# Expert rows 0 and 1 placed between two output halves, with head 0's and head 1's searches rearranged

**Profile.** How to read it: one execution, slowest core, us unless ns; L and a number is a source line. 1 busy time by engine, 2 the same in 40 slices (tenths; PEclk the granted TensorE clock), 3 DMA queues, 4 the chain that set the end, 5 groups by cost and what they waited for, 6 DMA issues and landing times.

```text
span 1267.0 us, 14106 instructions
## 1 busy us (share of the span) xinstructions
PE 1140.1 (90%) x4824; PEld 696.8 (55%) x4824; DVE 865.2 (68%) x2320; ACT 311.8 (25%) x1005; POOL 331.8 (26%) x285
## 2 busy tenths in 40 slices
PE   9999999989999999999999899999777777777777
PEld 6866658767856678786656454554232323323322
DVE  2758735566445787863897777777778777777665
ACT  0125300244111232421232222232222222222222
POOL 0000000000011000000444544545644544454430
PEclk9999999999999999999999999999999999999999
DMA  8851256833145566454999999999999999999995
GB/s 337 312 202 67 100 199 253 309 112 133 67 199 196 208 216 227 191 194 173 373 377 423 423 424 423 423 423 424 424 423 424 423 423 424 423 423 423 423 424 215
DMA packets 54022, 389.10 MB, mean 307 GB/s; under 512 B 8088, under 2 KB 9624, under 8 KB 14784
## 3 DMA queue, kind: packets, MB, share of 16 engines
q0 software_dynamic: 37792, 269.63, 51.4%
q1 hardware_dynamic: 16160, 118.59, 24.6%
HBM read 387.12 MB, written 1.07 MB: 306 GB/s over the span
## 4 chain that ended last, share of the span: by engine, by line
PE 52%; DMA 34%; DVE 10%; ACT 2%; issue 1%; POOL 0%; SPq 0%; DVEq 0%; ACTq 0%
PE bank L566 15%; PE bank L560 13%; DMA wring<-peer_uv_in,arena 11%; DMA arena<-peer_uv_in,arena 9%; PE bank L1153 9%; DMA const<-peer_uv_in,arena 8%; DMA hT<-peer_uv_in,arena 5%; PE bank L1048 2%; PE bank L595 2%; PE bank L968 2%; DVE arena L1644 1%; PE bank L641 1%; DVE arena L1652 1%; PE bank L627 1%; PE bank L791 1%
## 5 line engine op out<-in xcount | busy, mean ns | idle before, releaser
L1153 PE MATMUL bank<-arena 128*128 128x512 f32 x424 | 202.6, 609 | 40.9 <-ACT arena L1609 40.8
L1153 PE MATMUL bank<-wring,arena 128*128 128x512 f32 x376 | 179.1, 610 | 38.8 <-ACT arena L1609 38.8
L566 PE MATMUL bank<-hT,wring 128*128 128x256 f32 (+1 forms) x896 | 172.5, 351 | 1.0 <-ACT arena L1393 1.0
L2442 POOL TENSOR_TENSOR small<-small,const 128x1 f32<-128x1 f32 (+3 forms) x18 | 16.7, 927 | 566.8 <-DVEq L1656 260.1
L2371 DVE CUSTOM_DVE_ANT_0 arena<-arena 128x1024 f32<-128x1024 f32 x106 | 129.3, 1223 | 50.8 <-DMA arena<-peer_uv_in,arena 50.6
L566 PEld LDWEIGHTS bank<-hT,wring 128*128 128x128 f32 x896 | 150.2, 190 | 24.3 <-issue 8.4
L1153 PEld LDWEIGHTS bank<-arena 128*128 128x128 f32 x424 | 78.2, 194 | 150.4 <-issue 80.8
L2481 POOL DMA_INDIRECT arena<-peer_uv_in,arena x104 | 124.8, 1200 | 132.9 <-PE bank L1153 110.8
L2371 DVE CUSTOM_DVE_ANT_0 wring<-wring,arena 128x1024 f32<-128x1024 f32 x94 | 114.7, 1221 | 44.0 <-DMA wring<-peer_uv_in,arena 43.8
L2481 POOL DMA_INDIRECT wring<-peer_uv_in,arena x94 | 113.9, 1211 | 110.1 <-PE bank L1153 98.8
L1153 PEld LDWEIGHTS bank<-wring,arena 128*128 128x128 f32 x376 | 68.3, 191 | 134.7 <-issue 69.9
(11 more groups left out here) (250 smaller groups left out, 1526.7 us busy)
## 6 DMA issues: line engine op xcount, KB each, us to landing
wring<-w_in SPq DMA_DIRECT2D x22, 2048.0 KB, 8.2
wring<-ada_in SPq DMA_DIRECT2D x12, 2048.0 KB, 9.2
wring<-wo_in SPq DMA_DIRECT2D x5, 2048.0 KB, 7.9
wring<-br_in SPq DMA_DIRECT2D x2, 2048.0 KB, 9.3
arena<-pq_in SPq DMA_DIRECT2D x2, 2048.0 KB, 9.8
wring<-w1b_in SPq DMA_DIRECT2D x2, 1120.0 KB, 8.8
const<-const_in SPq DMA_DIRECT2D x1, 2188.5 KB, 17.8
arena<-cmp_in SPq DMA_DIRECT2D x2, 1024.0 KB, 10.9
```

Source lines behind the costliest of these rows:

```text
L566: ins = pe.matmul(bank[:, at:at + n_tok], w[:, k, col:col + P], rhs[:, k, :], start=(k == 0), stop=(k == KC - 1))
L1153: ins = pe.matmul(sums_of[half][:, :], diag[:, at % NDIAG, :], v_row[slot_of[at]][:, half * 512:(half + 1) * 512], start=(n == 0), stop=(n ...
```

**Old kernel.**

| what | value |
|---|---|
| time, median of 3 (lowest to highest) | 1267.8 us (1267.05 to 1268.56) |
| profiled execution: its time, its span | 1268.92 us, 1267.0 us |
| PE, DVE, ACT, POOL busy | 90%, 68%, 25%, 26% |
| mean traffic, read from memory | 306 GB/s, 387.12 MB |
| GB/s of slices 18 to 22 (of 40, each 31.7 us; slice 21 starts at 633.5 us, counted from 1) | 194, 173, 373, 377, 423 |
| granted TensorE clock, mean | 0.99 |
| one dot of a row (DVE, line 2371, 128 x 1024) | 1223 ns |

**Reference program.**

```python
def block(xb):                                   # 128 tokens; 256 tokens are two blocks
    q = (xb @ w_query).reshape(128, 8, 2, 128)
    s = jnp.einsum('mhpd,hpnd->mhpn', q, sub_keys)
    s1, i1 = lax.top_k(s[:, :, 0], 16)
    s2, i2 = lax.top_k(s[:, :, 1], 16)
    cand = (s1[..., :, None] + s2[..., None, :]).reshape(128, 8, 256)
    cidx = (i1[..., :, None] * 128 + i2[..., None, :]).reshape(128, 8, 256)
    top, pos = lax.top_k(cand, 16)
    idx = jnp.take_along_axis(cidx, pos, axis=-1)
    g = jax.nn.softmax(top, axis=-1)
    act = jax.nn.gelu(jnp.einsum('mhkd,md->mhk', expert_u[idx], xb))
    w = g * act
    return jnp.einsum('mhk,mhkd->md', w, expert_v[idx])
x = x + g2 * peer(modulate(x))                   # x of the mixer: x + g1 * (merged @ w_out)
```

**Patch.** Rows 0 and 1 are multiplied after the first output half of tile 1 and ahead of its second half. The three buffers that the second half frees are used from row 8 on; row 7 takes the buffer of row 0. For head 0 the weights need only values, so its second eight positions are found and decoded after the weights of rows 0 and 1; tile 1's residual additions on VectorE follow them, the second behind row 5. Head 1's queries and scores stand behind row 3 (before: row 1), its search behind rows 9 and 11 in two lumps (before: spread from row 5 to row 9). Heads 2 and 3 of tile 0 are scored one by one, behind rows 7 and 17, and not together behind row 9. Later query pieces move by a few rows.

```diff
-        new_slots = {0: [LAST_EARLY, ONCE, 0, BRANCH_SLOT, GATES_SLOT] + slots_in(("wo2", 0, 0)) + [5] + slots_in(("wo2", 0, 1)),
+        new_slots = {0: [LAST_EARLY, ONCE, 0, BRANCH_SLOT, GATES_SLOT] + slots_in(("wo2", 0, 0)),
+                     8: [5] + slots_in(("wo2", 0, 1)),
...
-        plan = [(1, ("head1",))] + [(row, ("q", 1, n + 1, 0)) for n, row in enumerate((3, 5, 7))] + [(9, ("ps", 0, 1)), (11, ("pT", 1))]
-        plan += [(row, ("q", 2, n, 0)) for n, row in enumerate((13, 17, 21, 25))] + [(29, ("ps", 0, 2))]
-        plan += [(row, ("q", 0, n, 1)) for n, row in enumerate((15, 19, 23, 27))]
...
+        plan = [(1, ("out",)), (3, ("head1",)), (5, ("q", 1, 1, 0)), (7, ("hs", 2))]
+        plan += [(11, ("q", 1, 2, 0)), (13, ("q", 1, 3, 0)), (15, ("pT", 1)), (17, ("hs", 3))]
+        plan += [(row, ("q", 2, n, 0)) for n, row in enumerate((19, 23, 27, 31))] + [(33, ("ps", 0, 2))]
+        plan += [(row, ("q", 0, n, 1)) for n, row in enumerate((17, 21, 25, 29))]
...
-            choice_at.setdefault(5 + n * 5 // 16, []).append((1, n))
+            choice_at.setdefault(9 if n < 8 else 11, []).append((1, n))
...
             out_rows(0, 1)
-            out_rows(1, 1)
...
+                            if piece[0] == "out":
+                                out_rows(1, 1)
...
+                            elif piece[0] == "hs":
+                                for b in range(2):
+                                    taken(pe, ("pq", 1, 2 * (piece[1] % 2) + b, 0))
+                                head_scores(piece[1])
...
-                if g == 0:
+                if at == 4:
                     x1_squares(1)
...
-                    if at == 4:
+                    if at == 0:
+                        choice_weights(0)
+                    if at == 8:
                         rms_begin(sumsq[:, 1:2], 6)
-                    if at == 6:
+                    if at == 12:
                         rms_end(h2, 1)
...
                     if at == 1:
+                        rest_of_first()
+                    if at == 5:
                         out_rows(1, 1)
...
+            def first_weights():
+                step(dve.max(tops[:, 8:TOPK], work_a))
+                step(dve.max(tops[:, TOPK + 8:2 * TOPK], work_b))
...
+                step(dve.match_replace(work, best[:, 0:8], cand, -3e38))
+                settle()
+                step(dve.max(best[:, 8:TOPK], work))
...
+            def rest_of_first():
+                step(dve.max_index(topi[:, 8:TOPK], tops[:, 8:TOPK], work_a))
+                step(dve.max_index(topi[:, TOPK + 8:2 * TOPK], tops[:, TOPK + 8:2 * TOPK], work_b))
+                step(dve.max_index(bpos[:, 8:TOPK], best[:, 8:TOPK], work))
+                settle()
+                step(dve.tensor_copy(topf, topi))
+                decode(TOPK // 2, "idx_ready")
+                out_rows(0, 1)
...
             merge(1, 1)
-            for part in (3, 4, 5):
-                choose(0, part)
...
-            decode(TOPK // 2, "idx_ready")
-            out_rows(0, 1)
-            choice_weights(0)
+            first_weights()
...
-                    if at == 11:
+                    if at == 14:
                         root(1)
```

More of the change, by code:

```diff
@@ L400, in program @@
         pieces = {}
-        plan = [(1, ("head1",))] + [(row, ("q", 1, n + 1, 0)) for n, row in enumerate((3, 5, 7))] + [(9, ("ps", 0, 1)), (11, ("pT", 1))]
-        plan += [(row, ("q", 2, n, 0)) for n, row in enumerate((13, 17, 21, 25))] + [(29, ("ps", 0, 2))]
-        plan += [(row, ("q", 0, n, 1)) for n, row in enumerate((15, 19, 23, 27))]
-        plan += [(row, ("q", 3, n, 0)) for n, row in enumerate((35, 39, 43, 47))] + [(49, ("ps", 0, 3))]
-        plan += [(row, ("q", 1, n, 1)) for n, row in enumerate((51, 55, 59, 63))]
+        plan = [(1, ("out",)), (3, ("head1",)), (5, ("q", 1, 1, 0)), (7, ("hs", 2))]
+        plan += [(11, ("q", 1, 2, 0)), (13, ("q", 1, 3, 0)), (15, ("pT", 1)), (17, ("hs", 3))]
+        plan += [(row, ("q", 2, n, 0)) for n, row in enumerate((19, 23, 27, 31))] + [(33, ("ps", 0, 2))]
+        plan += [(row, ("q", 0, n, 1)) for n, row in enumerate((17, 21, 25, 29))]
+        plan += [(row, ("q", 3, n, 0)) for n, row in enumerate((37, 41, 45, 49))] + [(51, ("ps", 0, 3))]
+        plan += [(row, ("q", 1, n, 1)) for n, row in enumerate((53, 57, 61, 65))]
         plan += [(row, ("q", 2, n, 1)) for n, row in enumerate((67, 71, 75, 79))]
@@ L1062, in head_scores @@
             def head_scores(h):
-                taken(pe, ("pq0", h))
                 bank = job(("ps0", h))
@@ L1159, in _ @@
                         for piece in filler(group_of[at]):
-                            if piece[0] == "head1":
+                            if piece[0] == "out":
+                                out_rows(1, 1)
+                            elif piece[0] == "head1":
                                 head_queries(1)
                                 queries(1, 0, 0)
+                                taken(pe, ("pq0", 1))
                                 head_scores(1)
+                            elif piece[0] == "hs":
+                                for b in range(2):
+                                    taken(pe, ("pq", 1, 2 * (piece[1] % 2) + b, 0))
+                                head_scores(piece[1])
                             elif piece[0] == "q":
@@ L1609, in _ @@
                     act.activation(diag[:, (at + r) % NDIAG, :], ident, ACT.Copy, scale=wcur[:, w:w + 1]).then_inc(sem("diag_ready"), 1)
-                if g == 0:
+                if at == 4:
                     x1_squares(1)
                 for piece in filler(g - 1) if g else []:
+                    if piece[0] == "out":
+                        continue
                     if piece[0] == "head1":
@@ L2247, in choose @@
                 else:
-                    dve.wait_ge(sem("scores"), 1 if head == 1 else head // 2 + 1)
+                    dve.wait_ge(sem("scores"), head if head < 4 else head // 2 + 2)
                 if part == 0:
@@ L2414, in result @@
                     link(tt(x3[:, t, c], x3[:, t, c], scaled, ALU.add), "result")
+            def first_weights():
+                step(dve.max(tops[:, 8:TOPK], work_a))
+                step(dve.max(tops[:, TOPK + 8:2 * TOPK], work_b))
+                settle()
+                step(tt(cand.rearrange("p (a b) -> p a b", a=TOPK), every(tops[:, 0:TOPK], TOPK, 2),
+                        every(tops[:, TOPK:2 * TOPK], TOPK), ALU.add))
+                ts(esum[:, 0:1], best[:, 0:1], -1.0, ALU.mult).then_inc(sem("top_neg"), 1)
+                settle()
+                step(dve.match_replace(work, best[:, 0:8], cand, -3e38))
+                settle()
+                step(dve.max(best[:, 8:TOPK], work))
+                settle()
+                dve.wait_ge(sem("top_neg"), 1)
+                dve.sem_inc(sem("top_sub"), 1)
+            def rest_of_first():
+                step(dve.max_index(topi[:, 8:TOPK], tops[:, 8:TOPK], work_a))
+                step(dve.max_index(topi[:, TOPK + 8:2 * TOPK], tops[:, TOPK + 8:2 * TOPK], work_b))
+                step(dve.max_index(bpos[:, 8:TOPK], best[:, 8:TOPK], work))
+                settle()
+                step(dve.tensor_copy(topf, topi))
+                decode(TOPK // 2, "idx_ready")
+                out_rows(0, 1)
             first_eight()
             merge(1, 1)
-            for part in (3, 4, 5):
-                choose(0, part)
[L2420 to L2424, removed]
-            decode(TOPK // 2, "idx_ready")
-            out_rows(0, 1)
-            choice_weights(0)
+            first_weights()
             for half in range(2):
```

**Outcome.**

| | before | after |
|---|---|---|
| time, median of 6 | 1267.94 us (1267.05 to 1269.13) | 1276.07 us (1275.64 to 1280.5) |
| span of the profiled execution | 1267.0 us | 1274.1 us |
| PE, DVE, ACT, POOL busy | 1140.1, 865.2, 311.8, 331.8 us | 1139.8, 865.8, 311.6, 330.6 us |

A forecast was written before the change was run, and what follows sets the result against it. The prediction took the stage as bound by the row gathers. Empty-queue losses of 1.4 us at gather 8 and 2.6 us at gather 16 sum to 4.0 us, as before, so 1268.0 us, range 1265.0 to 1271.2.

The forecast's parts named there:

- What bounds the stage: Row gathers at 423 GB/s: only bandwidth lost while the stream builds up, about 4 us in all, can move the end.
- Rows 0 and 1 sooner: Ahead of the second output half: row 0's multiply at about 613.6 us against 618.8, gather 7 at 615.3 against 619.25.
- Gathers 8 to 10 later: They wait for buffers of the second output half's weights; gather 8 brings bytes at 626.4 us, 1.4 us lost.
- Head 1's search starts at row 9, at about 634.1 us: On VectorE, head 1's index search was to start at row 9, about 634.1 us, against 629.1 before.
- The search's own length: Head 1's search: about 9.2 us of its own plus two dots and 3 us of small steps, indices at about 646.4.
- The hole at gather 16: Head 1's first gather brings bytes at 648.8 us, the queue is empty at 646.2: 2.6 us lost.
- The way to the slower side: Scores or row 9 3 us later, search lump holds back rows 8 to 11, gather 16 slips: 1271.3 us; slower 0.27.

**Why the prediction was wrong.**

The prediction said 1268.0 us, no change; the kernel took 1276.07 us, 8.1 us more than the 1267.94 us of before. The main cause: the first gather of head 1 (gather 16) went out 7.9 us later, 49.5 instead of 41.7 us behind the first gather of all, because head 1's search started 11.2 us later (37.6 instead of 26.3 us) and was shorter by only 3.4 us (12.0 from start to indices, against 15.3). The DMA engines ran dry meanwhile, at 20 GB/s between 648 and 652 us, and a stage that otherwise moves 423 to 424 GB/s to its end can't win that back.

Point by point:

- **What bounds the stage.** The prediction said that only the bandwidth lost while the stream of gathers builds up could move the end. That was right: from 664 us on both kernels run at 424 or 425 GB/s.
- **Rows 0 and 1 sooner.** Forecast for row 0's multiply 613.6 us, measured 613.7; for gather 7 615.3, measured 615.9. The direction was right, and it was worth nothing. That the clock times agree so well is in part luck, as the first gather of this execution went out 1.1 us sooner than in the kernel before. Counted from it, row 0 came at 12.1 us where 10.9 were forecast, and gather 7 at 14.3 where 12.6 were.
- **Gathers 8 to 10 later.** Forecast 1.4 us of empty queue, measured about 3: between 624 and 628 us only 107 of 424 GB/s flowed, 4 x (1 - 107 / 424) = 3.0. The term was mis-sized, but it isn't where the time went: with gather 8 held back by 2.8 us more, the stage from the first gather to the end took 672.1 us instead of 672.5, in one traced execution. The prediction added this hole to the one at gather 16; the run shows no such sum.
- **Head 1's search starts at row 9, at about 634.1 us: the step that failed.** It started at 639.2 us, and counted from the first gather at 37.6 instead of 31.4, 6.2 us late. The prediction put nothing into this start for waits between engines. But the dots of rows 8 and 9 and the search itself stand on VectorE behind the weights of rows 6 to 9, and these need short steps of 0.2 us on ScalarE. ScalarE works in program order, and its copy of head 1's queries, which waits for TensorE, stood ahead of the first of these steps: 4.4 us of waiting there, then 3.2 us for the next query piece ahead of the second, while VectorE idled 5.9 and 1.5 us. The Trainium skill says in PSUM — Partial Sum Buffer, section Engine vs sequencer instructions, that the queues of ScalarE, VectorE and GpSimd are strict FIFO. The trace agrees: the step of 0.2 us whose operands were there at 628.1 us ran at 633.99, behind three copies. The rest of the delay is row 9's data: in the run with ScalarE's copies one group later, row 9's dot had to wait for them until 635.19 us, 8.2 us after its gather was issued (626.96). With the change that gather was issued at 626.24, so without ScalarE's waits the dot could have begun at about 634.5 instead of 636.2 and the search at about 636.1 instead of 639.2 us. By this estimate ScalarE's order is 3.1 of the 6.2 us, and the other 3.1 are row 9's data, behind which the change had put the search.
- **The search's own length.** Forecast 634.1 to 646.4, 12.3 us; measured 639.2 to 651.1, 12.0 us. Right. In the search before, though, the prediction counted five dots: the fifth began at 644.12 us, 0.3 us ahead of gather 16, so four lie inside, and the small steps of two groups make up the rest.
- **The hole at gather 16.** Forecast 2.6 us of empty queue. The three windows from 644 to 656 us at 367, 20 and 176 GB/s make it (57 + 404 + 248) x 4 / 424 = 6.7 us. This is the term that the late start made too small.
- **The way to the slower side** named the scores or row 9 coming 3 us late, and gather 16 slipping, ending at 1271.3 us. That gather 16 slips was right. Row 9's dot was late, but the scores didn't hold the search (their copy was done at 633.9 us), and ScalarE's order, which did, was not named.

The 7.9 us split as follows, from the traces of the kernels before and after and of one with head 1's queries, scores and search placed as before and the rest of the change kept. Head 1's score products came 2.3 us later by the output order (27.2 instead of 24.9 us behind the first gather) and 4.0 us more in the change, where they stand behind row 3 instead of row 1 (31.2); between those products and the search's first step passed 6.3 instead of 1.5 us, 4.9 more; the search itself took 3.4 less. 2.3 + 4.0 + 4.9 - 3.4 = 7.8.

Each half of the change costs time without the other. With the searches as before and rows 0 and 1 between the output halves, the ratio to the kernel before was 1.0035 (1.0019 to 1.0051). With the new searches and the second output half back ahead of row 0, it was 1.0041 (1.0028 to 1.0055). VectorE's new order for head 0 and the later query pieces were kept in both, and no run shows what they cost alone. Of the second, ScalarE's order is 3 us: letting it copy head 1's pieces one group later brought 1.0041 to 1.0017 (1.0008 to 1.0026), and gather 16 from 47.4 to 44.2 us. With the output order of the change the same move brought only 2.1 us in the trace, because VectorE then waited 2.7 us for row 9's data, about 1.1 us of it (an estimate) for a dip of the clock at rows 0 and 1; its times don't show the gain beyond their noise. Moving the search alone from behind rows 9 and 11 to rows 7 and 9 brought gather 16 to 44.1 us in the trace, yet the time (1275.12 us, four executions from 1272.88 to 1278.83) doesn't settle how much of it remains. That ScalarE's order is worth about 3 us in the change as it stands too is the estimate above; no time shows it there.

**What to carry to other kernels.**

Where a queue runs dry, look for the last thing that its next request needs and follow only that; a hole ahead of it was free here (in one traced execution) as long as the later one stayed where it was. A short step put behind a PSUM copy on the same in-order engine takes on the copy's wait, so when a matmul piece is moved, look at what stands behind its copy, and place the copy where its data are there. A search tied to a row also waits for that row's gather, which leaves only as fast as buffers come free.

**What the runs showed of the hardware.**

A gather of 1 MB takes longer from issue to use than its bytes: row 8's gather was issued at 625.72 us in the kernel with ScalarE's copies later, on a dried-up queue, and the dot that waited for it began at 631.19 us, 5.5 us later, of which the bytes are 2.5 us at 424 GB/s. The next gather was issued 1.2 us behind it and shared the DMA engines. By the fit in the Trainium skill, DMA: Bandwidth & Descriptors, section Anatomy of one DMA — SWDGE (gpsimd) path (2.0 us plus the bytes at 436 GB/s), 1.05 MB would take an estimated 4.4 us; the trace has 1.1 us more.

The granted clock fell to 0.50 (the lower level, 1.2 GHz) from 613 to 616 us in that same execution, and eight 128x512 products then took 5.4 us instead of 3.6 or 3.7. TensorE had just idled 2.1 us. Four more such dips in the windows of 4 us between 640 and 660 us, one in each of four other executions, also followed an idle stretch of TensorE, of 2.1 to 3.0 us: with the second output half ahead of row 0 it idled 3.0 us, the clock was 0.50 from 653 to 658 us, and eight products took 6.7 us. But an idle stretch need not bring a dip: in the kernel after TensorE idled 2.7 us ahead of 613.68 us, and the clock stayed at 1.00 from 612 to 624 us. So an edit that leaves TensorE idle can have the products behind the gap run 1.7 to 3.1 us longer in some executions and not in others.
